# Joining the front, stick-breaking and MLA stages of an encoder block, with the projections of a step in one place

## The chip, the cores and the metric

One Trainium2 chip, all eight NeuronCores, one program. Each core computes 1024 of the 8192 positions; cores 2b and 2b+1 share batch element b. The metric is device time in microseconds of the slowest core.

In the rows, PE is the TensorE matmul, PEld its weight load, DVE the VectorE, ACT the ScalarE, POOL the GpSimd and SP the SyncE; a name with q is that engine's queue of instructions that issue DMAs or wait. PSUM has eight banks: `psA` is banks 0 to 3, `psB` 4 to 7. L303 is line 303 of the kernel.

## What is computed

The reference is one residual block of a hybrid encoder; this is its first half, where the change lies:

```python
h = rmsnorm(x, g_attn_pre)                 # x: (4, 2048, 2048)
proj = h @ w_in
q_sb, k_sb, v_sb, c_q, c_kv, k_rope = jnp.split(proj, split_points, axis=-1)
o_sb = stick_breaking_attention(q_sb, k_sb, v_sb)      # 8 heads x 128, strictly causal
q = rmsnorm(c_q, g_cq) @ w_uq              # 8 heads x (128 + 64 rotary)
kv = rmsnorm(c_kv, g_ckv) @ w_ukv          # 8 heads x (128 keys + 128 values)
o_mla = mla_attention(q_nope, rope(q_rope), k_nope, rope(k_rope), v_mla)
mixed = concat([rmsnorm(o_sb, g_out_sb), rmsnorm(o_mla, g_out_mla)])
x = x + rmsnorm(mixed @ w_o, g_attn_post)
```

Stick-breaking: with z the scaled score, `a[t,s] = sigmoid(z[t,s]) * prod_{s<j<t} (1 - sigmoid(z[t,j]))`, and the output is `a @ v`. The second half (a width-3 convolution over `h @ w_up`, a gated GELU, `w_down`) isn't touched.

## The kernel before

The kernel has stages with a barrier of all five engines behind each; a letter names the functions of a stage (`a_pe`, `a_act` and so on).

**Stage 1 (`a_...`, L232 to L545).** Every core norms all 2048 positions of its batch element and keeps them transposed in `xT` (2048 features x 2048 positions, bf16). x comes as 16 pieces `x_p` of 128 positions and all 2048 features (1 MB) into three buffers `xa`. ACT squares a piece (`square`, L366), PE sums it with a matrix of ones (L273), ACT takes Ln and Exp (L374, L376) for the inverse root, and DVE scales in 16 instructions of 128 columns (`norm`, L491). Four pieces make a batch n of 512 positions. For it PE makes two latent kv products (`ckv`, L303, 16 matmuls each), the key-rotary product (L318) and its pair sum (L330), and ACT and DVE norm and rotate. DVE also computes an angle table per batch (`table`, L470 to L484, of the positions in `tmpi`), ACT its sine (`sine`, L385). `select` (DVE, L494) and `lower` (ACT, L389) pick the core's own 256 of the 512 positions into `xO`. The projections of head 0 (`F0`: K n over 512 positions in L283, V n over 256 in L288, Q over own positions in L294) stand between these; of 16, six stand in batches 0 and 1, three behind batch 3. Then come the latent q products of four groups of own positions with `wcq` (L345, 64 matmuls a group), their norm (DVE, L537), and the other seven projections between them. Ahead of everything PE, ACT and DVE wait for 80 on `s_const`, so for all five constants; SP issues `gp`, `tmpi`, `cbf`, two pieces of x, then `hf`, `sel`, `pairsum`. POOL issues the weights `wckv`, `wkr`, `wk`, `wv` at once, `wcq` and `wq` when all is normed.

**Stage 2, stick-breaking (`b_...`, L623 to L824).** 160 steps, 20 a head. A step t treats two blocks (two chains a and b, one block of 128 keys each) for 258 own columns (256 and a halo of two). PE's order in a step is written out in `b_pe`:

```python
z(t)                                     # scores (L698, mask L700), waits for EZ of step t-1
for u, i in place.get(2 * t, []): unit_mm(u, i)
complete(t - 2)                          # L709
cumulate(t - 1)                          # L717, waits for Ln of step t-1
weigh(t - 2)                             # L727, weighted values, waits for Am
for u, i in place.get(2 * t + 1, []): unit_mm(u, i)
```

ACT makes `EZ` = exp(z) (L758), `EC` = exp of the cumulated sum (L772) of the step before, and `SP` = Ln(EZ + 1) (L778); DVE makes `Am` = EZ x EC (L808). EZ has two buffers, so exp(z) of step t waits for Am of step t-2. Where a chain reaches its last block, DVE copies its output to `ob` (L798) and scales it (L801), ACT squares it (L767); the first `weigh` of the next chain waits for the copy. Between these PE computes the next head's projections: `units` lists them (K, Q, V and the sums of squares SS), `unit_sched` spreads their matmuls by `COST` over the places 0 to 37 of a head's 40, two places a step, and DVE evacuates a unit in the place where it ends (`unit_evac`). Head 7 has only SS. POOL asks for the next `wk`, `wq`, `wv` in `b_pool`, the first of them behind the barrier, SP for the masks `msk`. After the last step one more SS stands behind the loop (L749).

**Stage 3, MLA (`c_...`, L878 to L1053).** SP loads `mskm`, POOL `wuv`, `wuq`, `wuk`. PE first makes 28 units, the prologue: 16 `vm` (2 matmuls of 512), 4 `qn`, 4 `qr` (4 matmuls of 258), 4 `kn` (2 of 512), over four banks of `psB`, evacuated by DVE (L929 to L935). Then come 160 steps with scores (L966, L967), exp (L1008), values and denominators; other units are placed between.

**Memory.** `Arena` gives out SBUF by hand. `wcq`, `wq`, `cqnT` and `qT0` take the memory of the x buffers; stage 2's tiles that of stage 1's temporaries; stage 3's that of `xT`, `wk` and stage 2's tiles. The barriers guard that.

Of the kernel before, what the change touches and what calls it, by code (L numbers as in the profile page):

```python
# [15 lines left out]
D = 2048  # L16
# [74 lines left out]
def build_program():  # L91
# [6 lines left out]
    x_p = din("x_p", [16, 128, 16, 128])  # L98
# [69 lines left out]
    s_const, s_cset = sem("const_loaded"), sem("const_set")  # L168
# [13 lines left out]
    xa = [AR.alloc(f"xa{i}", [128, 16, 128], F32) for i in range(3)]  # L182
    sq = [AR.alloc(f"sq{i}", [128, 16, 128], BF16) for i in range(2)]
    rsb = [AR.alloc(f"rsb{i}", [128, 128], F32) for i in range(2)]
    wkr = AR.alloc("wkr", [128, 16, 128], BF16)
    wckv = AR.alloc("wckv", [128, 16, 256], BF16)
    tmpi = AR.alloc("tmpi", [128, 512], I32)
    tang = AR.alloc("tang", [128, 512], F32)
    tflg = AR.alloc("tflg", [128, 512], F32)
    CS = [AR.alloc(f"CS{i}", [128, 512], F32) for i in range(2)]  # L190
    krt = AR.alloc("krt", [128, 512], F32)
# [4 lines left out]
    s_xa = [sem(f"xa_loaded{i}") for i in range(3)]  # L196
# [11 lines left out]
    sp.dma_start(out=gp[:], in_=gp_d.ap()).then_inc(s_const, 16)  # L208
    sp.dma_start(out=tmpi[:], in_=bass.AP(pos_ctx, 0, [[0, 128], [1, 512]])).then_inc(s_pos, 16)
    sp.dma_start(out=cbf[:], in_=cbf_d.ap()).then_inc(s_const, 16)  # L210
# [5 lines left out]
    FQ = [("K", 2), ("V", 4), ("V", 5)]  # L216
    FQ2 = [("K", 3), ("V", 6), ("V", 7)]
    F0 = []
    for n in range(2):
        F0 += [("K", n), ("V", 2 * n), ("V", 2 * n + 1)]  # L220
    F0 += FQ + FQ2 + [("Q", s) for s in range(4)]


    AR.release("xa0", "xa1", "xa2", "sq0", "sq1")
    wcq = AR.alloc("wcq", [128, 16, 512], BF16)
    wq = AR.alloc("wq", [128, 16, 128], BF16)
    cqnT = AR.alloc("cqnT", [128, 4, 4, CHP], BF16)
    qT = [AR.alloc("qT0", [128, 4, CHP], BF16)]

    def a_sp():  # L230
        def load(p):
            if p >= 3:  # L232
                sp.wait_ge(s_nrm, p - 2)
            sp.dma_start(out=xa[p % 3][:], in_=x_p.ap()[p]).then_inc(s_xa[p % 3], 16)

        load(0)
        load(1)
        sp.dma_start(out=hf[:], in_=hf_d.ap()).then_inc(s_const, 16)
        sp.dma_start(out=sel[:], in_=sel_d.ap()).then_inc(s_const, 16)
        sp.dma_start(out=pairsum[:], in_=psum_d.ap()).then_inc(s_const, 16)  # L240
        for p in range(2, 16):
            load(p)
            if p in (4, 8, 12):
                sp.wait_ge(s_tab, 2 * (p // 4))
                sp.dma_start(out=tmpi[:], in_=bass.AP(pos_ctx, (p // 4) * 512, [[0, 128], [1, 512]])).then_inc(s_pos, 16)

    def a_pool():
        pool.dma_start(out=wckv[:], in_=wckv_d.ap(), max_dma_last_dim=8192).then_inc(s_wckv, 16)
        pool.dma_start(out=wkr[:], in_=wkr_d.ap(), max_dma_last_dim=8192).then_inc(s_wkr, 16)
        pool.dma_start(out=wk[:], in_=wk_d.ap()[0], max_dma_last_dim=8192).then_inc(s_wk, 16)  # L250
        pool.dma_start(out=wv[:], in_=wv_d.ap()[0], max_dma_last_dim=8192).then_inc(s_wv, 16)
        pool.wait_ge(s_nrm, 16)
        pool.wait_ge(s_one, 16)
        pool.dma_start(out=wcq[:], in_=wcq_d.ap(), max_dma_last_dim=8192).then_inc(s_wcq, 16)
        pool.dma_start(out=wq[:], in_=wq_d.ap()[0], max_dma_last_dim=8192).then_inc(s_wq, 16)

# [8 lines left out]
    def a_pe():  # L265
        def ones(p):
            if p >= 16:
                return
            pe.wait_ge(s_sq, p + 1)
            if p >= 2:  # L270
                pe.wait_ge(s_ln, p - 1)
            for k in range(16):
                r = mm(PS(p % 2, 0, 128), cbf[:, ONES, :], sq[p % 2][:, k, :], start=(k == 0), stop=(k == 15))  # L273
            r.then_inc(s_one, 1)
# [22 lines left out]
        def ckv(n, j):  # L297
            pe.wait_ge(s_wckv, 16)
            pe.wait_ge(s_nrm, 4 * n + 4)
# [6 lines left out]
        pe.wait_ge(s_const, 80)  # L306
        for p in range(4):
            ones(p)
        for n in range(4):
            ckv(n, 0)  # L310
            ones(4 * n + 4)
            ckv(n, 1)
            ones(4 * n + 5)
# [6 lines left out]
            ones(4 * n + 6)  # L320
# [5 lines left out]
            if n < 2:  # L326
                first(3 * n)
            ones(4 * n + 7)
            pe.wait_ge(s_krt, n + 1)
            mm(PS(5, 0, 512), pairsum[:], krt[:], start=True, stop=True).then_inc(s_krs, 1)  # L330
            if n < 2:
                first(3 * n + 1)
                first(3 * n + 2)
        for u in (6, 7, 8):
            first(u)
        pe.wait_ge(s_wcq, 16)
        pe.wait_ge(s_ckn, 8)
        pe.wait_ge(s_rs, 16)
        for s in range(4):
# [7 lines left out]
            first((9, 11, 13, 15)[s])  # L347
# [8 lines left out]
            if s < 3:  # L356
                first((10, 12, 14)[s])

    def a_act():
        def square(p):  # L360
            if p >= 16:
                return
            act.wait_ge(s_xa[p % 3], 16 * (p // 3 + 1))
            if p >= 2:
                act.wait_ge(s_one, p - 1)
            act.activation(sq[p % 2][:], xa[p % 3][:], AF.Square).then_inc(s_sq, 1)  # L366

        def rsqrt(p):
            if p >= 16:
                return  # L370
            act.wait_ge(s_one, p + 1)
            if p >= 2:
                act.wait_ge(s_nrm, p - 1)
            act.activation(rsb[p % 2][:], PS(p % 2, 0, 128), AF.Ln, scale=1.0 / D, bias=eps_t[:]).then_inc(s_ln, 1)  # L374
            act.wait_ge(s_ln, p + 1)
            act.activation(rsb[p % 2][:], rsb[p % 2][:], AF.Exp, scale=-0.5).then_inc(s_rs, 1)  # L376
# [1251 lines left out]
```

## Time and profile before

| | us |
|---|---|
| timed runs: median, lowest of 3 | 2102.33, 2101.03 |
| profiled execution | 2095.68 |
| its span on the slowest core (core 6) | 2094.6 |
| spans of the eight cores | 2078.6 to 2094.6 |
| PE, DVE, ACT busy in the span | 1865.8, 810.0, 769.1 |

The kernel has a second half that fills 1030 to 2095 us. Times below are from the start of the span. A chain row gives a start, a duration and what the path that ended last was in; "x16" is a count of instructions; a bracket tells how long the engine had been idle and what released it. A PE duration in the time-ordered view (0.27 us for 258 columns) overlaps with the next matmul's; the distance of two starts is what one costs.

### The profile page before, as it was taken

Reading aid. Unit: us, or ns where it says so; the run is one execution under the profiler, and the core shown is the slowest. Engines: PE = TensorE matmul, PEld = TensorE weight load, DVE = VectorE, ACT = ScalarE, POOL = GpSimd, SP = SyncE. Lnnn points to the kernel's source line nnn. Section 1 sums busy time; section 2 is a strip of 40 time slices with the busy share of each in tenths; the row PEclk is TensorE's granted clock in tenths of the full one; section 3 lists DMA queues with packets and bytes.
Section 4 is the critical chain, followed back from the end, with each engine's and each line's share of the span. In section 5 each row is a group of like instructions: output and inputs, shape, how many; then the busy total and the mean of one; then the engine's idle time right before and its main releaser. Section 6 shows DMA issues by size and latency. Waiting matters only on the chain.

```text
span 2094.6 us, 36903 instructions; the slowest of 8 cores (2078.6 to 2094.6 us)
## 1 busy us (share of the span) xinstructions
PE 1865.8 (89%) x13904; PEld 1329.8 (63%) x13904; DVE 810.0 (39%) x1242; ACT 769.1 (37%) x1252; POOL 96.4 (5%) x185
## 2 busy tenths in 40 slices
PE   0585979999998588998998999999999998999994
PEld 0352857777774266675445888888888886444442
DVE  1785024444444433332565444444444443011032
ACT  1453246666667244554555222222222221011010
POOL 0000000000000000000000000000000010000000
PEclk9997989999999899999999999999999999999997
DMA  6443040211110453002334444344344454744445
GB/s 133 125 132 71 1 74 12 41 21 32 21 22 1 81 94 54 8 8 74 109 121 125 77 82 71 72 81 81 65 78 82 74 94 94 133 78 74 81 121 181
DMA packets 39467, 155.99 MB, mean 74 GB/s; under 512 B 4344, under 2 KB 5752, under 8 KB 34808
## 3 DMA queue, kind: packets, MB, share of 16 engines
q0 software_dynamic: 28048, 97.00, 26.9%
q1 hardware_dynamic: 11248, 56.62, 8.7%
q8 instruction: 117, 1.92, 0.4%
q14 instruction: 54, 0.44, 0.1%
HBM read 233.83 MB, written 16.78 MB: 120 GB/s over the span
## 4 chain that ended last, share of the span: by engine, by line
PE 76%; ACT 6%; DMA 6%; DVE 6%; issue 4%; SPq 0%; DVEq 0%; ACTq 0%; POOL 0%; POOLq 0%
PE psA L1332 14%; PE psB L1332 14%; PE psA L1447 6%; PE psB L1447 5%; PE psB L656 4%; PE psB L661 4%; DMA out<-xo 3%; PE psA L1130 2%; PE psB L658 2%; PE psA L1132 2%; DVE Am L808 2%; DVE xT L491 2%; PE psB L288 1%; DMA pairsum_s<-pairsum 1%; ACT EC L772 1%
## 5 line engine op out<-in xcount | busy, mean ns | idle before, releaser
L1332 PE MATMUL psA<-h2T,wu 128*128 128x258 bf16 x2752 | 309.7, 273 | 0.6 <-DVE Y L1367 0.6
L1332 PE MATMUL psB<-h2T,wu 128*128 128x258 bf16 x2752 | 309.7, 273 | 0.0
L1332 PEld LDWEIGHTS psA<-h2T,wu 128*128 128x128 bf16 x2752 | 269.2, 98 | 34.3 <-issue 0.9
L1332 PEld LDWEIGHTS psB<-h2T,wu 128*128 128x128 bf16 x2752 | 269.3, 98 | 33.5
L808 DVE TENSOR_TENSOR Am<-EZ,EC 128x516 bf16<-128x516 f32 x160 | 111.5, 697 | 233.8 <-ACT EC L772 233.8
L1343 ACT ACTIVATE A<-psB,gp_s 128x1032 f32<-128x1032 f32 x44 | 53.4, 1213 | 253.0 <-PE psB L1332 250.6
L1008 ACT ACTIVATE Pm<-psA 128x516 bf16<-128x516 f32 x160 | 95.6, 597 | 137.9 <-PE psA L967 68.5
L1343 ACT ACTIVATE A<-psA,gp_s 128x1032 f32<-128x1032 f32 x44 | 53.3, 1211 | 213.2 <-PE psA L1332 209.4
L1359 DVE SCALAR_TENSOR_TENSOR A<-psB,gp_s,A 128x1024 f32<-128x1024 f32 x44 | 56.5, 1283 | 186.2 <-ACT A L1343 186.2
L758 ACT ACTIVATE EZ<-psA 128x516 f32<-128x516 f32 x160 | 96.0, 600 | 86.9 <-DVE Am L808 66.7
L1447 PE MATMUL psA<-wdp,G 128*128 128x512 bf16 x528 | 122.1, 385 | 5.9 <-DVEq L165 5.9
L656 PE MATMUL psB<-xT,wk 128*128 128x512 bf16 x448 | 118.5, 385 | 3.7 <-DMA wk<-wk_p 2.6
L772 ACT ACTIVATE EC<-psA 128x516 f32<-128x516 f32 x160 | 95.7, 598 | 64.6 <-PE psA L717 64.4
L1447 PE MATMUL psB<-wdp,G 128*128 128x512 bf16 x528 | 119.3, 379 | 0.0
L1359 DVE SCALAR_TENSOR_TENSOR A<-psA,gp_s,A 128x1024 f32<-128x1024 f32 x44 | 56.5, 1284 | 136.0 <-ACT A L1343 136.0
L1466 ACT ACTIVATE junkF<-psA 128x512 bf16<-128x512 f32 x16 | 9.6, 597 | 247.6 <-PE psA L1447 216.6
L778 ACT ACTIVATE SP<-EZ 128x516 bf16<-128x516 f32 x160 | 100.4, 627 | 0.1
L661 PE MATMUL psB<-wv,xT 128*128 128x256 bf16 x768 | 99.4, 272 | 0.0
L1447 PEld LDWEIGHTS psA<-wdp,G 128*128 128x128 bf16 x528 | 52.2, 99 | 70.3 <-issue 9.8
L1447 PEld LDWEIGHTS psB<-wdp,G 128*128 128x128 bf16 x528 | 51.7, 98 | 62.3
L1478 DVE TENSOR_TENSOR y<-psA,gfp_b 128x512 f32<-128x512 f32 x12 | 8.3, 692 | 214.1 <-ACT junkF L1466 214.1
L698 PE MATMUL psA<-qT,kT 128*128 128x258 bf16 x320 | 69.8, 274 | 16.3 <-DMA msk<-msb 9.2
(225 smaller groups left out, 2794.6 us busy)
## 6 DMA issues: line engine op xcount, KB each, us to landing
wu<-wup_p POOLq DMA_DIRECT2D x88, 512.0 KB, 7.0
wdp<-wdn_p POOLq DMA_DIRECT2D x44, 512.0 KB, 5.3
xa<-x_p SPq DMA_DIRECT2D x16, 1024.0 KB, 6.1
wo<-w_o POOLq DMA_DIRECT2D x4, 2048.0 KB, 15.2
xr<-x_own SPq DMA_DIRECT2D x8, 1024.0 KB, 7.7
x1s<-yv SPq DMA_DIRECT2D x8, 1024.0 KB, 4.8
xo<-x1s SPq DMA_DIRECT2D x16, 512.0 KB, 4.9
out<-xo SPq DMA_DIRECT2D x16, 512.0 KB, 5.6
```

Source lines behind the costliest of these rows:

```text
L656: r = mm(PS(b, 0, 512), wk[:, i, :], xT[:, i, n * 512:(n + 1) * 512], start=(i == 0), stop=(i == 15))
L661: r = mm(PS(b, 256 * (i // 16), 256 * (i // 16) + 256), xT[:, k, t * 128:(t + 1) * 128], wv[:, k, :], start=(k == 0), stop=(k == 15))
L698: r = mm(PS(c, 0, CH), kT[h % 2][:, kb * 128:(kb + 1) * 128], qT[h % 2][:, s, 0:CH], start=True, stop=(mi is None))
L758: act.activation(EZ[t % 2][:], psA[:, 0:2, 0:CH], AF.Exp).then_inc(s_ez, 1)
L772: act.activation(EC[:], psA[:, 2:4, 0:CH], AF.Exp).then_inc(s_ec, 1)
L778: act.activation(SPt[t % 2][:], EZ[t % 2][:], AF.Ln, bias=1.0).then_inc(s_spl, 1)
L808: dve.tensor_tensor(Am[i % 2][:], EZ[i % 2][:], EC[:], ALU.mult).then_inc(s_am, 1)
L1008: act.activation(Pm[t % 3][:], psA[:, b:b + 2, 0:CH], AF.Exp, scale=SC_ML).then_inc(s_p, 1)
L1332: r = mm(PS(4 * hh + s, 0, CH), wu[i][hh][:, k, :], h2T[:, k, s, 0:CH], start=(k == 0), stop=(k == 15))
L1343: act.activation(A0[hh][:, :, 0:CH], PST(4 * hh)[:, :, 0:CH], AF.Identity, scale=gp[:, CW2 + col:CW2 + col + 1], bias=gp[:, CB + col:CB + ...
L1359: dve.scalar_tensor_tensor(A1[hh][:], U[:, :, 1:257], gp[:, CW1 + col:CW1 + col + 1], A0[hh][:, :, 2:CH], ALU.mult, ALU.add).then_inc(s_t1, 1)
L1447: r = mm(PS(tb, 0, 512), G[:, c, tb * 128:(tb + 1) * 128], wdp[cc][:, q, :], start=(c == 0), stop=(c == NCT - 1))
```

## The change

Stages 1, 2 and 3 lose the barriers between them and are tied by semaphores. In stage 1:

- x comes as 32 pieces `x_p` of 256 positions and 512 features (0.5 MB) into seven buffers `xa`; four pieces make a group g of 256 positions, two groups a batch. Squares are four of 1024 elements a group (four buffers `sq`), sums accumulate over the four, norming has 16 instructions of 256 columns a group.
- `gp`, `cbf`, `hf` have semaphores of their own; `sel` and `pairsum` are issued behind x piece 3 and waited for later; `hf` is issued last. POOL waits for x piece 2 ahead of `wckv`, `wkr` and for the first norming ahead of `wk`, `wv`.
- DVE's table of the next batch and `select` stand behind both norms of the batch; ACT's `lower` behind the sine. SP waits for the table ahead of the eight pieces of a batch from batch 1 on (as `tmpi` is loaded there).
- Batch 2 gets its three head-0 projections too; the last seven go behind the latent sums (`F0_CQ`).
- `msk` and the head-1 weights `wk`, `wv`, `wq` are loaded in stage 1, each when its last reader is done.

In stage 2: `| 1` puts all matmuls of a step's units in the place behind `weigh`; EZ has three buffers; head 7 gets the 28 prologue units of stage 3, two a step from step 5 on, evacuated from banks 6 and 7 by DVE; their weights are asked for when the last Q of head 6 is projected. In stage 3: the last SS is a unit of head 0; PE waits for all units, the last EZ and EC and the last copies ahead of its first scores; `wo` loads wait for the last unit of stage 2.

```diff
-    x_p = din("x_p", [16, 128, 16, 128])
+    x_p = din("x_p", [32, 128, 4, 256])
...
-    F0 += FQ + FQ2 + [("Q", s) for s in range(4)]
+    F0_CQ = [[("K", 3), ("V", 6)], [("Q", 0), ("V", 7)], [("Q", 1)], [("Q", 2), ("Q", 3)]]
...
+        for p in range(8):
             load(p)
-            if p in (4, 8, 12):
-                sp.wait_ge(s_tab, 2 * (p // 4))
-                sp.dma_start(out=tmpi[:], in_=bass.AP(pos_ctx, (p // 4) * 512, [[0, 128], [1, 512]])).then_inc(s_pos, 16)
+            if p == 3:
+                sp.dma_start(out=sel[:], in_=sel_d.ap()).then_inc(s_const, 16)
+                sp.dma_start(out=pairsum[:], in_=psum_d.ap()).then_inc(s_const, 16)
+        for n in range(1, 4):
+            sp.wait_ge(s_tab, 2 * n)
+            sp.dma_start(out=tmpi[:], in_=bass.AP(pos_ctx, n * 512, [[0, 128], [1, 512]])).then_inc(s_pos, 16)
+            for p in range(8 * n, 8 * n + 8):
+                load(p)
+        sp.dma_start(out=hf[:], in_=hf_d.ap()).then_inc(s_hf, 16)
+        sp.wait_ge(s_nrm, 32)
+        sp.wait_ge(s_one, 32)
+        sp.dma_start(out=msk[:], in_=msb_d.ap()).then_inc(s_msk, 16)
...
     def a_pool():
+        pool.wait_ge(s_xa[2], 16)
         pool.dma_start(out=wckv[:], in_=wckv_d.ap(), max_dma_last_dim=8192).then_inc(s_wckv, 16)
         pool.dma_start(out=wkr[:], in_=wkr_d.ap(), max_dma_last_dim=8192).then_inc(s_wkr, 16)
+        pool.wait_ge(s_nrm, 1)
...
-        pool.wait_ge(s_nrm, 16)
-        pool.wait_ge(s_one, 16)
+        pool.wait_ge(s_nrm, 32)
+        pool.wait_ge(s_one, 32)
         pool.dma_start(out=wcq[:], in_=wcq_d.ap(), max_dma_last_dim=8192).then_inc(s_wcq, 16)
...
         for n in range(4):
-            ckv(n, 0)
-            ones(4 * n + 4)
-            ckv(n, 1)
-            ones(4 * n + 5)
+            g = 2 * n + 2
+            for q in range(4):
+                ones(g, q)
+            ckv(n, 0)
+            ckv(n, 1)
...
         for n in range(4):
-            table(n + 1)
-            norm(4 * n + 4)
-            select(n)
-            norm(4 * n + 5)
+            g = 2 * n + 2
+            norm(g)
...
-            norm(4 * n + 7)
+            norm(g + 1)
+            table(n + 1)
+            select(n)
...
-    barrier()
...
-    EZ = [AR.alloc(f"EZ{i}", [128, 2, CH], F32) for i in range(2)]
+    EZ = [AR.alloc(f"EZ{i}", [128, 2, CH], F32) for i in range(3)]
...
             units += [(h, "SS", h - 1)]
+            units += [(h, "vm", n) for n in range(16)] + [(h, kind, n) for kind in ("qn", "qr", "kn") for n in range(4)]
...
                     if h == 7:
-                        q = 10 + i // 4
+                        q = 10 + j | 1
                     else:
-                        q = min(39, int(done / total * 37.999))
+                        q = min(39, int(done / total * 37.999)) | 1
...
+        pe.wait_ge(s_f0e, len(F0))
+        pe.wait_ge(s_cqn, 16)
         for t in range(NT + 2):
...
     def b_act():
+        act.wait_ge(s_cso, 4)
+        act.wait_ge(s_cqn, 16)
...
-                if t >= 2:
-                    act.wait_ge(s_am, t - 1)
-                act.activation(EZ[t % 2][:], psA[:, 0:2, 0:CH], AF.Exp).then_inc(s_ez, 1)
+                if t >= 3:
+                    act.wait_ge(s_am, t - 2)
+                act.activation(EZ[t % 3][:], psA[:, 0:2, 0:CH], AF.Exp).then_inc(s_ez, 1)
...
     def c_pe():
-        for u in range(NP):
-            if u >= 4:
-                pe.wait_ge(s_mue, u - 3)
-            munit_mm(u, pro_bank(u))
         pe.wait_ge(s_mml, 16)
+        pe.wait_ge(s_pje, len(units))
+        pe.wait_ge(s_ez, NT)
+        pe.wait_ge(s_ec, NT)
+        for c in range(2):
+            pe.wait_ge(s_oc[c], 16)
```

## Rows read from the trace of the kernel before

**Rows 1.** The page: its header, and the granted clock in 40 slices.

```profile
span 2094.6 us, 36903 instructions; the slowest of 8 cores (2078.6 to 2094.6 us)
...
PEclk9997989999999899999999999999999999999997
```

**Rows 2.** Busy time by stretch: engine busy us (instructions), granted clock, DMA share, GB/s.

```profile
160.00:180.00 20.00, 4.74 (x28) 2.46 (x24) 17.52 (x47) 9.12 (x11) 0.00 (x0) 0.63 0.11 46
260.00:280.00 20.00, 8.20 (x44) 4.62 (x42) 1.67 (x4) 2.90 (x6) 1.78 (x3) 0.69 0.59 100
330.00:385.00 55.00, 54.48 (x436) 41.59 (x435) 23.50 (x43) 35.06 (x64) 1.06 (x2) 1.00 0.12 20
...
700.00:720.00 20.00, 4.76 (x20) 1.97 (x21) 4.38 (x11) 0.75 (x2) 3.92 (x7) 0.53 0.79 136
```

**Rows 3.** The chain of waits, 0 to 290 us: start, us, what.

```profile
8.08 29.75 DMA pairsum_s<-pairsum
...
73.26 5.24 PE psA L303 x16
...
109.79 3.45 PE psA L303 x16
...
122.17 3.61 ACT xO L389
...
146.40 3.45 PE psA L303 x16
...
181.73 9.09 PE psA L303 x32
...
266.50 9.11 DMA wk<-wk_p
```

**Rows 4.** Instructions in order, first 60 us, and one group of stage 1.

```profile
38.01 0.55 DVE L473 TENSOR_SCALAR tang<-tmpi,gp_s 128x512 f32<-128x512 int32 x1 [38.01 <-DMA pairsum_s<-pairsum]
...
43.69 1.28 ACT L385 ACT_TABLE_LOAD   x1 [43.69 <-DVE tang L484]
...
45.52 3.69 ACT L366 ACTIVATE sq<-xa 128x2048 bf16<-128x2048 f32 x2
...
L423 ACT ACTIVATE rbk<-psB,eps_t 128x512 f32<-128x512 f32 x4 | 2.7, 671 | 0.0
```

**Rows 5.** Instructions in order of time, around the border to stage 2.

```profile
264.22 1.67 DVE L537 SCALAR_TENSOR_TENSOR cqnT<-psA,gp_s,rbk 128x258 bf16<-128x258 f32 x4 [9.66 <-ACT rbk L454]
...
285.67 0.27 PE L698 MATMUL psA<-qT,kT 128*128 128x258 bf16 x1
```

**Rows 6.** DMA issues of the page: KB each, median us to landing.

```profile
xa<-x_p SPq DMA_DIRECT2D x16, 1024.0 KB, 6.1
...
wcq<-wcq_p POOLq DMA_DIRECT2D x1, 2048.0 KB, 18.2
...
gp_s<-gp SPq DMA_DIRECT2D x1, 196.0 KB, 2.8
```

**Rows 7.** Instructions in order of time, one step of head 4.

```profile
559.99 0.63 ACT L778 ACTIVATE SP<-EZ 128x516 bf16<-128x516 f32 x1
...
561.79 0.39 PE L717 MATMUL psA<-SP,cbf_s 128*128 128x258 bf16 x2
```

**Rows 8.** Who waited for whom, 285 to 605 us: us, times, longest.

```profile
PE psA L698 <- ACT EZ L758: 1.6, 5, 0.5
```

**Rows 9.** Instructions in order of time, two steps of head 7.

```profile
672.21 0.60 ACT L758 ACTIVATE EZ<-psA 128x516 f32<-128x516 f32 x1 [0.34 <-DVE Am L808]
...
674.26 0.60 ACT L758 ACTIVATE EZ<-psA 128x516 f32<-128x516 f32 x1 [0.44 <-DVE Am L808]
```

**Rows 10.** Instructions in order of time, around the border to stage 3.

```profile
700.03 0.76 DVE L798 COPY ob<-psB 128x258 f32<-128x258 f32 x2 [0.77 <-PE psB L727]
...
721.93 6.07 DVE L935 CAST vm<-psB 128x512 bf16<-128x512 f32 x10 [0.16 <-PE psB L914]
...
733.79 0.27 PE L966 MATMUL psA<-qn,kn 128*128 128x258 bf16 x1 [1.46 <-DVE kn L933]
```

More of the change, by code:

```diff
@@ L265, in a_pe, with ones @@
     def a_pe():
-        def ones(p):
-            if p >= 16:
+        def ones(g, q):
+            if g >= 8:
                 return
+            p = 4 * g + q
             pe.wait_ge(s_sq, p + 1)
[L270 to L273, printed above, removed]
+            if q == 0 and g >= 2:
+                pe.wait_ge(s_ln, g - 1)
+            for k in range(4):
+                r = mm(PS(g % 2, 0, 256), cbf[:, ONES, :], sq[p % 4][:, k, :], start=(q == 0 and k == 0), stop=(q == 3 and k == 3))
             r.then_inc(s_one, 1)
@@ L319, in a_pe @@
             r.then_inc(s_kr, 1)
-            ones(4 * n + 6)
+            for q in range(4):
+                ones(g + 1, q)
             pe.wait_ge(s_cks, 2 * n + 2)
@@ L355, in a_pe, with square, rsqrt @@
             r.then_inc(s_cql, 1)
-            if s < 3:
-                first((10, 12, 14)[s])
+            for _ in F0_CQ[s]:
+                first(u)
+                u += 1
     def a_act():
-        def square(p):
-            if p >= 16:
+        def square(g):
+            if g >= 8:
                 return
[L363 to L369, printed above, removed]
-                return
[L371 to L376, printed above, removed]
+            for p in range(4 * g, 4 * g + 4):
+                act.wait_ge(s_xa[p % NXA], 16 * (p // NXA + 1))
+                if p >= 4:
+                    act.wait_ge(s_one, p - 3)
+                act.activation(sq[p % 4][:], xa[p % NXA][:], AF.Square).then_inc(s_sq, 1)
+        def rsqrt(g):
+            if g >= 8:
+                return
+            act.wait_ge(s_one, 4 * g + 4)
+            if g >= 2:
+                act.wait_ge(s_nrm, 4 * (g - 1))
+            act.activation(rsb[g % 2][:], PS(g % 2, 0, 256), AF.Ln, scale=1.0 / D, bias=eps_t[:]).then_inc(s_ln, 1)
+            act.wait_ge(s_ln, g + 1)
+            act.activation(rsb[g % 2][:], rsb[g % 2][:], AF.Exp, scale=-0.5).then_inc(s_rs, 1)
         def sine(n):
@@ L433, in a_act @@
             sine(n + 1)
-            if n < 2:
+            lower(n)
+            square(g + 2)
+            if n < 3:
                 first(3 * n + 1)
                 first(3 * n + 2)
-        for u in (6, 7, 8):
-            first(u)
+        u = 9
         for s in range(4):
@@ L544, in build_program @@
     a_dve()
[L545 to L546 removed]
+    AR.release("wcq", "rsb0", "rsb1", "tmpi", "tang", "tflg", "CS0", "CS1", "CSh", "krt", "sqk", "rbk")
     kT.append(AR.alloc("kT1", [128, S], BF16))
@@ L1026, in c_dve @@
     def c_dve():
-        for u in range(NP):
-            munit_evac(u, pro_bank(u))
         for t in range(NT + 4):
```

298 lines of the change are left out of this document (157 added, 141 removed).

## The prediction

> **What bounds the kernel now.** I read the page first, then the busy time by stretch, the chain of waits, and the instructions in order of time around each border between stages. The page [rows 1] gives a span of 2094.6 us and a granted clock of 9 tenths or more in all but four of its 40 slices (7 tenths in the 4th and the last). The stretches say the rest [rows 2]: PE is busy 99% in the midst of the stick-breaking stage, 24% at 160 and at 700 us, and 41% at 260 us. So there are three places to win: the front of stage 1, the border to stage 2 (near 270 us), the border to stage 3 (near 700 us). The chain of waits [rows 3] shows the front: a transfer of `pairsum`, issued at 8.08, lands 29.75 us later, and one semaphore for all constants holds DVE, ACT and PE until then; the first latent matmul (call its start C0) comes at 73.26. The next three batches of 512 positions start at 109.79, 146.40 and 181.73, one every 36 us. At 266.50 the chain is a weight transfer of 9.11 us, because `wk` of the next head is asked for only behind the barrier.
>
> The profiled execution took 2095.68 us around that span; the timed runs have a median of 2102.33, so 6.7 more. I make the sum on the profiled execution and take the same difference off the median.
>
> **Change, part 1: the front of stage 1.** x comes in 32 pieces of 0.5 MB with seven buffers, constants have semaphores of their own, and the weights wait for the third piece. 1 MB of x lands in 6.1 us and the 0.19 MB of `gp` in 2.8 [rows 6]; a line through the two gives an estimate of 2 us of latency and 4.1 us per MB, so 2 us per new piece. Pieces 0 to 3 (the first group of 256 columns) are there at 14 to 15 us. The angle table takes 38.01 to 43.65 or so, 5.6 us [rows 4], needs only `gp` and the positions now, so it ends near 11; table load and sine (1.28 + 0.63) end at 13. The squares are four of 1024 elements, about half of 1.85 each [rows 4], so 3.7 a group: done at 17. Summing, Ln and Exp with a table load take 2.5 us: 19. Norming a group is 16 instructions of 256 columns; at 258 columns four took 1.67 us [rows 5], so 6.7 a group: 26. Group 1 follows at 37. But PE also wants group 2 squared before the first latent matmul, and its last piece needs a buffer that norming of group 1 frees at 32; with the 3 MB of weights and 6 MB of x in flight it lands near 40. C0 = 43. Gain so far 30 us. Bounds: 36 if the pieces come with no contention, 55 at the pace of the first transfers here (some 6.5 MB by 37.8 us, so 5.5 us per MB, for 9 MB).
>
> **Part 2: the batches.** In a batch nearly all is on one chain now. PE: two latent and one key-rotary product of 16 matmuls, 3 x 3.45 [rows 3]; the ones of the second group, 16 of 256 columns at half of 3.45 / 16, 0.11, so 1.75; the latent sum 0.45. ACT: Ln and Exp of 512, 0.67 each [rows 4]. DVE: two latent norms of 0.7, the norm of the second group 6.7, then the table of the next batch 5.6, which used to come ahead of the norms. Together 28 us. Then it forks. ACT does sine 1.9, the lower half of own positions 3.61 [rows 3], four squares 3.7 [rows 4]. SP waits for the table too (`tmpi` is free only then) and has the next batch of x behind that wait: 0.25 MB of positions and 2 MB, about 10.5 us. So x decides: 28 + 10.5 + 1.5 for the last square and its sums = 40. PE meanwhile has only two value products (7 us) and idles some 10 us, and it may come back at the lower of its two clocks. The trace: in the stretch from 160 to 180, where PE was busy for 4.74 of 20 us, the granted clock was 0.63, so 1.2 GHz for most of it [rows 2]; the product at 73.26, behind waits, took 5.24; those at 109.79 and 146.40, behind 9 us of work, took 3.45; the 32 at 181.73 took 9.09 instead of 6.9 [rows 3]. I take 5.24, so 42 a batch.
> By the Trainium skill ("TensorE: Matmul & The Clock Gate", section "Loop structure matters more than you think") waits inside a loop leave PE cold and the matmuls behind them run at the lower clock, which speaks against this order of work; by it a batch is 42, by the full-speed rows 40, and stage 2 begins 5 us earlier.
> The fourth batch waits for no square: it starts 27 us behind the third. C3 = 43 + 2 x 42 + 27 = 154, where it was 181.73. The gain of the front is 28 now.
>
> **Part 3: the end of stage 1.** `wcq` shares memory with the x buffers, so it is asked for when norming ends (24 us behind C2 = 127, so 151), lands 18.2 us later [rows 6], plus 2 for the masks that go on SP at the same moment: 171.5. The three head-0 projections that covered this before are now in the third batch, so PE idles some 8 us here. Then 4 x 64 matmuls at 0.11 (28.2), four times 1.0 for squares and sums, K 3.45, two V 7.0, four Q 7.1: 49.8. Last, evacuation and the first scores: stage 2 starts at 222. Its second `wk` was asked for behind the fourth K, 45 us ahead; mask and barrier are gone. Before, the step whose scores start at 285.67 [rows 5] is the fourth; three steps of 2.7 back, an undisturbed start would have been 277.7. Gain of parts 1 to 3: 55.7. Bounds 38 and 70.
>
> **Part 4: a step of stick-breaking.** The share (K 64 x 0.216, Q 64 and V 128 x 0.11, sums 0.6: 35.5 us a head over the 19 of 20 steps that have one, so 1.87; heads 0 to 5) moves wholly behind the weighted values; EZ gets a third buffer. PE was busy 54.48 of 55 us and waited for EZ 1.6 us in 320 [rows 2, 8], so nothing is to be won in these heads. What is late next: the cumulative sum now stands 0.66 us behind the step's start. Before, Ln ended at 560.62 and the sum began at 561.79 [rows 7]. In the new order EZ, EC and Ln follow at 0.7, 1.2 and 1.7 and end at 2.3 of a step of 2.85, so 1.2 us of air. One thing loses: where a chain ends, the values wait for DVE to copy the old output (two copies 0.76 [rows 10]), and an evacuation of 0.7 from the share just ended can stand ahead of it; the half share that covered it is gone. One such step per head, 0.4 us: 3 us. In heads 6 and 7 the steps take 2.05 (672.21 to 674.26, ACT held by Am [rows 9]); Ln, 0.28, sum 0.38, 0.15, EC, 0.48 give 1.93, or PE's 2.0 in head 6: 2 us won. Head 7 also takes the 28 units of the MLA prologue, two a step, 0.86 us on PE that idles there, and 0.7 + 2 x 0.61 us on DVE [rows 10], which is about the step itself. Part 4: 1 lost; bounds 12 lost, 5 won.
>
> **Part 5: the border to stage 3.** Before, the copy of the last weighted values ends at 700.79, the first MLA scores start at 733.79 [rows 10]: barrier, a weight transfer, 28 units. All are in head 7 or ahead; scores can start at 701. Gain 32.8; bounds 27 and 34 (the wait for the small weights in head 7 may cost some). The units leave stage 3 untouched, and behind it nothing changes.
>
> Sum: 55.7 - 1 + 32.8 = 87.5. Profiled execution 2095.7 - 87.5 = 2008; beside the timed runs 2102.3 - 87.5 = 2015.
>
> **Rivals.**
> A: the front is bound by transfers. For it: 16 DMA engines were busy 79% around 700 us with only 2.7 MB moved (136 GB/s over 20 us) [rows 2], and pairsum's 29.75 us. Against: 1 MB of x lands in 6.1 in the midst of stage 1. Then C0 is 55 and a batch 48 (x for two groups at 16 us instead of 10): stage 2 starts 24 us later, 2039.
> B: the joints close better: batches at 38 (ACT's branch, full clock), C0 36, end of stage 1 16 us earlier: 1999.
> C: small stalls in each step with a share (133 of them) eat half: 0.35 us each, as when DVE's evacuation of 0.7 stood ahead of the old output's copy half the time: 47 us, 2062, within 2%. Against: only three steps a head end a chain.
> D, the other side: the share becomes serial with ACT. Then a step is 0.44 of scores, 0.14, EZ, EC and Ln 1.6, 0.28, sums and values 0.66, share 1.87: 5.0 instead of 2.85, 133 times: 2015 + 286 = 2301. It decides where Ln of a step isn't ready when PE returns to the sum of the next; it is slower than before from 0.66 us a step. For it: ACT works 1.85 us in a row and PE now gives it scores once a step. Against: the sum uses Ln of the step before, so all 1.87 us of share lie in between.
> E: the change doesn't join what it says: a wait at the border (all `units` evacuated, `cqn`) falls late. These waits are for work that ended 1 us before; no more than 3 us, 2018.
>
> **How the numbers follow.** Forecast 0.72, A 0.14, B 0.08, C 0.04, D 0.02 (E lies inside the forecast). The forecast's own range is 2000 to 2032; with most of A and B it is 1996 to 2041. Faster by over 2% means under 2060, which is also what a measurement of this kernel tells from no change: forecast, A and B, 0.94; C 0.04; D 0.02.
>
> **What would show it.** C0 at 36 to 50, three further latent products 42, 42 and 27 apart with the last square waiting for x; `wcq` landing near 171 with PE idle before it; scores of stick-breaking from 222; heads 0 to 5 at the same length; no `psB` prologue behind 700 us of the old time, MLA scores within 2 us of the last copy. The forecast is wrong if PE waits in the middle of stick-breaking for Ln or for the output's copy by over 0.3 us a step, or if stage 2 begins behind 240.

## The result, and the profile after

The changed kernel runs in 0.9692 of the time before (95% interval 0.965 to 0.9733), 3.1% faster. Both kernels have executions in which one die of the chip is slower; the ratio, and every time below, is of executions without that. The changed kernel's profiled execution took 2036.73 us, where the one before took 2095.68. I had forecast 87.5 us; 59 came between the two profiled executions. The page's header, PE's busy time and the granted clock in 40 slices:

```profile
span 2035.7 us, 36567 instructions; the slowest of 8 cores (2029.9 to 2035.7 us)
...
PE 1857.9 (91%) x13776; PEld 1322.2 (65%) x13776; DVE 791.9 (39%) x1118; ACT 759.1 (37%) x1252; POOL 96.3 (5%) x185
...
PEclk7788999999999999999999999999999999999997
```

Against [rows 1]: the span is 58.9 us shorter. PE's busy time hardly moved (1865.8 before), so what went is idle time. The first four slices of the clock, 9, 9, 9, 7 before, now read 7, 7, 8, 8: PE starts sooner and works in bits. The 6th and the 14th, where the two later borders lay, read 8 before and 9 now.

The chain of waits of the kernel after, 0 to 260 us, which answers to [rows 3] (start, us, what; L323 are the latent products, L367 those with `wcq`; it was read in two windows that meet at 150 us, so the row at 142.69 has only 28 of its 32 products):

```profile
3.38 12.43 DMA xa<-x_p
...
17.09 0.96 ACT sq L389
...
26.28 9.78 DMA xa<-x_p
...
41.34 10.03 DMA xa<-x_p
...
53.72 8.42 PE psA L323 x32
...
84.57 1.20 SPq L241
...
85.86 9.64 DMA xa<-x_p
...
97.84 8.54 PE psA L323 x32
...
142.69 7.45 PE psA L323 x28
...
167.09 19.61 DMA wcq<-wcq_p
...
187.16 10.14 PE psA L367 x64
```

The reader is to see two things. Ahead of the first latent product at 53.7 a transfer of x stands three times, with 12.4, 9.8 and 10.0 us. And each batch begins the same way: SP issues the positions (84.57), x takes 9.6 us more, the products start at 97.84, 44 us behind the last batch. The 32 products take 8.3 to 8.5 us instead of the 6.9 of full speed; the granted clock in them is 0.81 to 0.84, as PE had been nearly idle just before. `wcq` is asked for at 167.09 and lands 19.6 us later.

The border to stage 3, instructions in order of time, as [rows 10]:

```profile
676.56 0.76 DVE L870 COPY ob<-psB 128x258 f32<-128x258 f32 x2 [0.77 <-PE psB L800]
...
677.47 0.27 PE L1005 MATMUL psA<-qn,kn 128*128 128x258 bf16 x1 [1.15 <-DVE ob L870]
...
677.99 0.17 DVE L884 COPY sqhH<-sqh 128x8 bf16<-128x8 bf16 x1
```

The first scores (677.47) start 0.15 us behind the last copy; before it was 33.0 us.

Where the 58.9 us come from, by three marks that both kernels have: the copy of the halo columns that DVE makes once a head (L812 before, L884 after), and the first MLA scores.

| stretch | before | after | gain | forecast |
|---|---|---|---|---|
| start to the halo copy of head 0 | 341.2 | 306.2 | 35.0 | 55.7 |
| to the halo copy of head 7 | 360.2 | 371.8 | -11.5 | -1 |
| to the first MLA scores | 32.3 | -0.5 | 32.8 | 32.8 |
| to the end | 1360.8 | 1358.2 | 2.6 | 0 |

The last line is no effect of the change that I can show: in the kernels below it lies between 1356.5 and 1363.9 with nothing changed there. The table is of the slowest core of each kernel. The first scores of stick-breaking start between 234.6 and 242.3 us on the eight cores of the changed kernel (mean 238.6), and the stretch before the MLA scores took 28.2 to 32.3 us before; so in these two rows a difference of 2 or 3 us between kernels is no more than that between cores of one kernel. Stage 2 hardly varies: 360.2 to 360.7 us before.

Stage 2 is longer by nearly the 12 us that I had given as the worst bound. From halo copy to halo copy, heads 1 to 4 take 57.0 to 57.6 us where they took 55.4 to 56.3, head 6 44.5 (43.2), head 7 42.3 (40.0). What PE waited for from 250 to 590 us (us in all, times, longest), as [rows 8]:

```profile
PE psB L713 <- DVE ssq L759: 4.8, 5, 1.0
PE psA L771 <- ACT EZ L830: 1.7, 6, 0.5
PE psA L790 <- ACT SP L850: 1.5, 6, 0.2
PE psB L800 <- DVE ob L870: 1.4, 6, 0.2
```

Before, only the wait for EZ (1.6) and 0.9 us without a releaser were there. New are the sums `ssq`, the Ln and the old output's copy. The largest, step 5 of head 2, in order of time:

```profile
370.35 1.24 PE L713 MATMUL psB<-xT,wk 128*128 128x512 bf16 x5
...
371.43 0.34 PE L728 MATMUL psB<-cbf_s,sqh 128*128 128x2 bf16 x8
...
371.70 0.17 PE L730 MATMUL psB<-cbf_s,sqhH 128*8 128x2 bf16 x1
371.87 0.69 DVE L740 CAST kT<-psB 128x512 bf16<-128x512 f32 x1
...
372.55 0.14 DVE L759 TENSOR_TENSOR ssq<-psB,ssq 8x1 f32<-8x1 f32 x1
...
372.81 0.38 PE L713 MATMUL psB<-xT,wk 128*128 128x512 bf16 x1 [0.95 <-DVE ssq L759]
```

K 2 of the next head ends near 371.4, the nine tiny matmuls of the sums SS take 0.36 us, and K 3 wants the bank that K 2 had: DVE comes to K 2's evacuation only behind an Am and ends it at 372.56, and PE has waited 0.95 us when K 3 starts. With the projections in two places, the scores or the weighted values of a step stood in this gap.

Head 7, DVE in order of time:

```profile
643.14 0.70 DVE L880 TENSOR_TENSOR Am<-EZ,EC 128x516 bf16<-128x516 f32 x1 [0.84 <-ACT EC L844]
643.75 1.28 DVE L748 CAST vm<-psB 128x512 bf16<-128x512 f32 x2
644.95 0.69 DVE L880 TENSOR_TENSOR Am<-EZ,EC 128x516 bf16<-128x516 f32 x1
```

Two evacuations of the MLA prologue (1.28 us) and one Am (0.6 until the next starts) make 1.9 us of DVE's work a step, in steps of 1.8 to 2.6 us. Where the units are `vm`, DVE goes through every second step without a pause and is idle 0.6 to 0.8 us in the others, until EC is there.

### The profile page after: what moved, and what is told of

The parts are those of the page before. It is cut to its first block, busy times and chain, and to the rows that moved or that the text cites. A ratio compares the mean times of both kernels' runs of the same rounds, so it can differ in the third digit from the quotient of the medians.

```text
span 2035.7 us, 36567 instructions; the slowest of 8 cores (2029.9 to 2035.7 us)
## 1 busy us (share of the span) xinstructions
PE 1857.9 (91%) x13776; PEld 1322.2 (65%) x13776; DVE 791.9 (39%) x1118; ACT 759.1 (37%) x1252; POOL 96.3 (5%) x185
## 3 DMA queue, kind: packets, MB, share of 16 engines
q0 software_dynamic: 28048, 97.00, 28.2%
## 4 chain that ended last, share of the span: by engine, by line
PE 80%; DMA 7%; DVE 4%; ACT 4%; issue 3%; SPq 0%; DVEq 0%; ACTq 0%; POOLq 0%
PE psA L1369 15%; PE psB L1369 15%; PE psA L1484 6%; PE psB L1484 6%; PE psB L713 5%; PE psB L718 4%; DMA xa<-x_p 3%; PE psB L715 2%; DMA out<-xo 2%; PE psA L1166 2%; PE psA L1168 2%; PE psB L800 2%; PE psA L790 2%; PE psA L367 2%; PE psA L771 1%
## 5 line engine op out<-in xcount | busy, mean ns | idle before, releaser
L880 DVE TENSOR_TENSOR Am<-EZ,EC 128x516 bf16<-128x516 f32 x160 | 111.4, 696 | 238.8 <-ACT EC L844 238.6
L1380 ACT ACTIVATE A<-psB,gp_s 128x1032 f32<-128x1032 f32 x44 | 53.5, 1215 | 252.5 <-PE psB L1369 250.2
L1380 ACT ACTIVATE A<-psA,gp_s 128x1032 f32<-128x1032 f32 x44 | 53.5, 1215 | 211.8 <-PE psA L1369 209.6
L713 PE MATMUL psB<-xT,wk 128*128 128x512 bf16 x448 | 107.5, 378 | 6.5 <-DVE ssq L759 6.5
L718 PE MATMUL psB<-wv,xT 128*128 128x256 bf16 x768 | 91.6, 272 | 0.0
L293 PE MATMUL psA<-sq,cbf_s 128*128 128x256 bf16 x128 | 25.3, 352 | 72.3 <-ACT sq L389 72.2
```

The lines of the kernel that those rows point to most:

```text
L713: r = mm(PS(b, 0, 512), wk[:, i, :], xT[:, i, n * 512:(n + 1) * 512], start=(i == 0), stop=(i == 15))
L718: r = mm(PS(b, 256 * (i // 16), 256 * (i // 16) + 256), xT[:, k, t * 128:(t + 1) * 128], wv[:, k, :], start=(k == 0), stop=(k == 15))
L880: dve.tensor_tensor(Am[i % 2][:], EZ[i % 3][:], EC[:], ALU.mult).then_inc(s_am, 1)
L1380: act.activation(A0[hh][:, :, 0:CH], PST(4 * hh)[:, :, 0:CH], AF.Identity, scale=gp[:, CW2 + col:CW2 + col + 1], bias=gp[:, CB + col:CB + ...
```

## The experiments

Times of marks are from one profiled execution each, of its slowest core. "Stage 2" is from the halo copy of head 0 to that of head 7. A ratio is given where a kernel has several executions that count; the others have one each: e2_ss 2031.39 us, e3_h7 2040.82, e4_bar 2051.37, e5_xfirst 2023.14, e6_wlate 2032.42 and e7_wcq4 2038.60, where the changed kernel has 2036.73 and 2036.95; e9_ez3 2087.97 and e10_placed 2115.46, where the kernel before has between 2089 and 2108. Their verdicts rest on the marks.

### 1. The placement undone: e1_split

```diff
-                        q = min(39, int(done / total * 37.999)) | 1
+                        q = min(39, int(done / total * 37.999))
```

> The changed kernel with one edit undone: in heads 0 to 6 a step's projections stand in both places again, behind the scores and behind the weighted values. Theory P (the placement costs time: PE meets the waits for the copy of the old output and for the second last unit's evacuation with nothing in between): heads 1 to 5 fall from 57.3 us to 55.0 to 55.6, head 6 from 44.9 to 43 or so, and with them stage 2 by 10 us. Rival Q (the longer heads come from the lost barrier, the third EZ buffer or loads beside): heads stay at 57.3.

Heads 1 to 5 took 55.3, 55.8, 55.5, 56.0 and 53.7 us (after: 57.0, 57.4, 57.2, 57.6, 55.7), head 6 42.4, head 7 42.4; stage 2 360.9 instead of 371.8. The ratio to the kernel before is 0.963 (0.9579 to 0.968). PE's waits from 250 to 590 us, the same view as above:

```profile
PE psA L771 <- ACT EZ L830: 1.9, 6, 0.5
PE psB L713 <- issue: 0.9, 5, 0.2
```

The waits for the sums, for Ln and for the copy are gone. P holds: the placement alone costs 11 us, nearly two a head. Stage 2 is 360.6 to 360.9 us on all eight cores, 371.7 to 373.5 in the changed kernel.

### 2. Only the sums elsewhere: e2_ss

```diff
-            done = 0.0
+            done, lo = 0.0, 0
...
-                        q = min(39, int(done / total * 37.999)) | 1
+                        q = max(lo, min(39, int(done / total * 37.999)) | 1)
+                        if u[1] == "SS":
+                            q = lo - 1 if i else q + 1
+                            lo = q + 1
```

> The changed kernel; only the nine sums of squares (SS) of heads 1 to 6 go to the place behind the next step's scores, so that K 3 starts behind that step's weighted values. If PE's wait of 0.95 us at K 3 comes from K 2's evacuation standing just ahead of it, the step with SS falls from 3.57 to 2.9 and a head from 57.3 to 56.6; if the wait is for something else on DVE, nothing changes.

Heads 1 to 4 took 56.1, 56.6, 56.4 and 56.7 us, 0.8 to 0.9 less each, head 6 43.6: stage 2 366.5. So the bank of K 2 behind the short unit is half of what the placement costs in a head. PE's waits of 4.8 us for it are gone; those for Ln (1.5) and for the copy (1.4 in six heads) are still there. They are part of the other half, and the rest of it no list of waits shows: the wait for EZ is as long with the placement as without.

### 3. The placement on the kernel before: e10_placed

The one line of experiment 1, the other way, in the kernel before.

> The kernel before with one edit: the projections of heads 0 to 6 all behind the weighted values, two EZ buffers, barriers and head 7 as they were. Theory P (placement alone costs): heads 1 to 5 go from 55.6 to 57.3 to 58, stage 2 gets 8 to 13 us longer, the kernel slower by 0.5%. Rival (it costs only together with the joined stages): 55.6.

Heads 1 to 5 took 58.0, 57.3, 57.0, 57.3 and 55.8 us, head 6 46.9, and stage 2 372.9 instead of 360.2: 12.6 more. On the five cores where head 6 took 45.2 or 45.3 (experiment 5 tells why), stage 2 took 371.2 to 371.4, so 11 more. PE waits 4.8 us for the sums here too. The cost needs neither the joined stages nor the third buffer.

### 4. The third EZ buffer on the kernel before: e9_ez3

```diff
-    EZ = [AR.alloc(f"EZ{i}", [128, 2, CH], F32) for i in range(2)]
+    EZ = [AR.alloc(f"EZ{i}", [128, 2, CH], F32) for i in range(3)]
...
-                if t >= 2:
-                    act.wait_ge(s_am, t - 1)
+                if t >= 3:
+                    act.wait_ge(s_am, t - 2)
...
```

> The kernel before with a third buffer for EZ and nothing else. Theory (scalar waits for Am only where PE leaves air): the last step of heads 0 to 5 falls from 2.05 to 1.5 us, heads 6 and 7 from 43.2 and 40.0 to 42 and 38.5, stage 2 is 4 to 6 us shorter. Rival (the loop of Ln, cumulative sum and EC holds the step, the buffer gives nothing): under 1 us.

Heads 1 to 4 stayed at 55.4 to 56.0 us, head 6 took 42.3 (43.2 before), head 7 37.9 (40.0); stage 2 is 3.7 us shorter, a little less than expected. Two steps of head 7, ACT in order of time, as [rows 9]:

```profile
681.02 0.59 ACT L758 ACTIVATE EZ<-psA 128x516 f32<-128x516 f32 x1
...
682.92 0.59 ACT L758 ACTIVATE EZ<-psA 128x516 f32<-128x516 f32 x1
```

1.90 us a step, where it was 2.05, and EZ waits for nothing. So the buffer gives what the sum of 1.93 said, 2.1 us in head 7 and 0.9 in head 6. In the others it gives 0.3 (head 1) and 0.4 (head 5), next to the 0.55 in each that I had expected, or nothing. With 37.9 as the length of head 7 without the prologue, the 28 units cost 4.4 us there (42.3 after), against 18.1 from the first of them to the scores before (715.69 to 733.79); ahead of that first one PE had waited 13.35 us for the transfer of `wuv`.

### 5. The prologue spread in head 7: e3_h7

```diff
-                        q = 10 + j | 1
+                        q = 10 + j
```

> The changed kernel; only the 28 prologue units of head 7 are spread one to a place, behind the scores and behind the weighted values, instead of two behind the values. Head 7 takes 42.3 us from the last-but-one to the last halo copy, 2.3 more than before. Theory P (two evacuations in a row behind the share hold Am back): 40.5 to 41. Rival (the load of DVE, 28 evacuations of 0.4 to 0.7 us, is the bound wherever they stand): 42 to 43.

Head 7 took 41.5 us, 0.8 less; head 6, which the line doesn't touch, 46.2 instead of 44.5. Neither theory was met. The other length of head 6 isn't the edit's. Both lengths stand side by side in each kernel that keeps SS in the place of the change: after the change three of the eight cores have 46.1 and five 44.5, here five have 46.1 or 46.2 and three 44.5. What tells them apart is the granted clock. Core 0 of the changed kernel (46.1), then core 1 (44.5), PE in order of time and a stretch of 6 us (PE busy us first, the granted clock third from the end):

```profile
601.49 0.38 PE L713 MATMUL psB<-xT,wk 128*128 128x512 bf16 x1 [1.80 <-DVE ssq L759]
600.00:606.00 6.00, 4.51 (x20) 2.68 (x21) 2.05 (x5) 2.13 (x5) 0.00 (x0) 0.72 0.00 0
...
606.74 0.38 PE L713 MATMUL psB<-xT,wk 128*128 128x512 bf16 x1 [1.76 <-DVE ssq L759]
605.00:611.00 6.00, 4.26 (x28) 2.69 (x29) 2.41 (x6) 3.70 (x8) 0.00 (x0) 1.00 0.00 0
```

In head 6 the wait of K 3 behind the sums is 1.8 us long, on every core of the seven kernels with this placement (the changed one, experiments 5 to 9, and experiment 3). Just behind it the clock falls to 1.2 GHz for a moment on 27 of these 56 cores, and these are the ones with the longer head 6, by 1.6 or 1.7 us. Where the sums or all projections stand elsewhere, PE has no such wait there, the clock stays at 1.00 through head 6 on all cores of the other seven kernels, and head 6 has one length in each, 42.4 with the placement undone. So the same stall of the placement has a second price, which falls on some cores of one execution and not on others; which ones is not shown.

### 6. Both barriers back: e4_bar

```diff
     a_dve()
+    barrier()
...
     b_dve()
+    barrier()
```

> The changed kernel with both barriers back, weights and units left where the change puts them. Theory J (the gain at the borders comes from weights asked for early and from the 28 units in head 7, not from the barriers): 2 to 5 us slower than the changed kernel, and the gap between the last copy and the first MLA scores stays under 3 us. Rival (the barriers themselves hold the engines): 10 us or more slower.

The first MLA scores come at 686.9, 9.4 us later (10.6 in the mean of the eight cores); 6.6 are there at the halo copy of head 0, 1.2 come in the heads (head 6 took 46.2 on this core, the clock of experiment 5) and 1.6 between the last copy and the scores. The execution took 14.6 us more; 5.2 of that lie behind the first MLA scores of the slowest core, 0.7 in the mean of the cores. So J, which had 2 to 5 us, is wrong for the first border, and right for the second; of the whole the rival's 10 us is nearer. The border to stage 2, in order of time:

```profile
240.89 0.55 POOL L274 DMA_DIRECT2D wq<-wq_p  x1 [21.66 <-PE psB L314]
...
246.99 0.37 PE L772 MATMUL psA<-qT,kT 128*128 128x258 bf16 x1 [6.65 <-POOLq L165]
```

POOL issues `wq` at 240.89, and PE is released by POOL's arrival at the barrier, 5.5 us later: a barrier behind a DMA issue waits for more than the 0.55 us of the issue. On the other cores it is 5.4 to 6.5 us. Before the change POOL had issued nothing for 83 us there, and it went on at 266.50, 0.6 us behind DVE's last instruction (265.89). Loading early and keeping the barrier would have lost part of the gain. At the second border most is due to the moved units: 1.7 us from copy to scores with a barrier, 33.0 before.

### 7. x ahead of the table: e5_xfirst

```diff
         for n in range(1, 4):
+            for p in range(8 * n, 8 * n + 4):
+                load(p)
             sp.wait_ge(s_tab, 2 * n)
...
-            for p in range(8 * n, 8 * n + 8):
+            for p in range(8 * n + 4, 8 * n + 8):
                 load(p)
```

> The changed kernel; only SP's order is changed: the first four x pieces of batches 1 to 3 are issued ahead of the wait for the angle table and the positions. Theory X (the batch waits for x behind the table: 9.6 us from the issue at 84.6 us to the landing at 95.5): ACT's branch is next, table end 30.8 + sine 1.9 + lower half 3.6 + squares 3.8 + sums 0.5, so the products of batches 1 and 2 start 40.5 us apart instead of 44.1 and 44.8, and stick-breaking starts 7 to 8 us earlier. Rival (transfers are slow because the eight cores load at once, wherever they are issued): 43 or more apart.

```profile
25.82 8.30 DMA xa<-x_p
...
39.40 8.50 DMA xa<-x_p
...
50.25 8.55 PE psA L325 x32
...
81.70 3.69 ACT xO L414
...
86.60 3.74 PE psA L295 x16
90.34 7.29 PE psA L325 x32
...
129.66 8.11 PE psA L325 x32
```

In this chain (0 to 150 us) the products start at 50.25, 90.3 and 129.7, 40.1 and 39.3 apart, and ACT's lower half `xO` (81.70) stands where the transfer was. X holds. Stick-breaking starts at 228.9 instead of 242.3 (226.6 instead of 238.6 in the mean of the cores), of which 3.5 us come from the first batch and 9.5 from the next two; I had expected 7 to 8 in all.

### 8. Later weights: e6_wlate

```diff
-        pool.wait_ge(s_nrm, 1)
+        pool.wait_ge(s_nrm, 5)
```

> The changed kernel; only wk and wv of head 0 wait for the fifth normed piece instead of the first. Theory (the 3 MB of weights share the DMA engines with x pieces 7 to 11, whose 10 us each stand twice in the chain ahead of the first latent product at 53.7): it starts at 48 to 50. Rival (a piece takes 10 us because of the other cores' reads, or the later weights only move the load to the next piece): 52 to 54.

```profile
25.46 7.23 DMA xa<-x_p
...
37.97 5.31 DMA xa<-x_p
...
48.62 11.40 DMA xa<-x_p
...
80.24 9.75 DMA xa<-x_p
...
92.34 8.68 PE psA L323 x32
```

The first product starts at 45.4 us (53.5 after), more than expected: the transfers in the chain take 7.2 and 5.3 us where they took 9.8 and 10.0. POOL now asks for `wk` and `wv` at 38.44 and 38.95, where it was 26.73 and 27.25, so the first of the two is over before them and the second is issued 0.5 us ahead of them. On all eight cores the first product is earlier, at 43.8 to 46.6 where it was 53.0 to 54.3: that is what the early load of the weights cost. But the next transfer takes 11.4, beside `wv`, and the second batch starts at 92.1, 46.7 behind the first. Stick-breaking starts 7.1 us earlier (7.5 in the mean).

### 9. wcq in quarters: e7_wcq4

```diff
+        for i in range(4):
+            pool.dma_start(out=wcq[:, 4 * i:4 * i + 4, :], in_=wcq_d.ap()[:, 4 * i:4 * i + 4, :], max_dma_last_dim=8192).then_inc(s_wcq4[i], 16)
...
+            if s == 0:
+                for i in range(4):
+                    pe.wait_ge(s_wcq4[i], 16)
+                    for j in range(4):
+                        for k in range(4 * i, 4 * i + 4):
...
```

> The changed kernel; only wcq is loaded in four quarters of its rows with a semaphore each, and the first group's products go through them quarter by quarter. Theory (the 19.6 us landing of wcq is on the path): products start at 174 instead of 187, the group ends near 190 instead of 197.3, and stick-breaking starts 7 us earlier. Rival (something else, as the pair sum and the norms of batch 3, is as late): 3 us or less.

```profile
182.07 2.04 PE L355 MATMUL psB<-krt,pairsum_s 128*128 128x512 f32 x2 [2.54 <-DVE krt L558]
...
184.34 9.25 PE L369 MATMUL psA<-xO,wcq 128*128 128x258 bf16 x64 [0.23 <-issue]
```

The products begin at 184.3, not at 174, and stick-breaking 3.7 us earlier on the slowest core, but in the mean of the eight cores only 1.3 (237.3 instead of 238.6, with 5 us and more between cores of one kernel). The rival was nearer: PE's own order holds it, at the pair sum of batch 3 (182.07), which waited 2.5 us for DVE. The landing of 19.6 us is in the chain, but hardly later than that.

### 10. Together: e8_all, e11_all_h7, e12_sel

e8_all has the edits of experiments 1, 7, 8 and 9, e11_all_h7 also that of 5.

> The changed kernel with four edits together: projections of heads 0 to 6 in both places of a step, x ahead of the table wait, wk and wv of head 0 at the fifth normed piece, wcq in quarters. If the savings found one by one add up (placement 11.1 us, x first 13.5, later weights 7, quarters 4, the last three in part the same wait): 25 to 32 us less than the changed kernel up to the first MLA scores, so those at 646 to 652 instead of 677.5, and a ratio to the kernel before of 0.955 to 0.96. Rival (later weights collide with x of batch 1 again, as when tried alone, and quarters give nothing once x is early): 20 to 24 us.

> As e8_all, and the prologue units of head 7 one to a place. When tried alone this made head 7 0.8 us shorter and head 6, which it doesn't touch, 1.6 longer. If head 6's length there only follows from how PE and ScalarE stand at its start (44.5 or 46.2 with the placement of the change), then here head 6 stays at 42.4 and head 7 is 1 us shorter; if the edit itself does it, head 6 is longer again.

e8_all: ratio 0.9554 (0.9541 to 0.9567), MLA scores at 649.8, 27.7 us earlier than after the change. The batches start at 45.6, 90.9, 129.8 and 154.6, where e5_xfirst had 50.0, 90.1, 129.4 and 154.5: later weights give nothing once x comes first, as the rival said, though the sum of the others (11.1 + 13.5, and 2.6 for the quarters on top of x first, 228.9 to 226.3) still makes 27.2. e11_all_h7: ratio 0.9552 (0.9535 to 0.9569); head 6 42.4, head 7 41.3 instead of 42.1. Here the edit does what it was made for and head 6 stays, on all eight cores.

e12_sel adds one thing more:

```diff
             table(n + 1)
-            select(n)
+            if n == 3:
+                select(2)
+            if n != 2:
+                select(n)
```

> As e11_all_h7, and DVE picks the own positions of batch 2 behind the rotary product of batch 3 instead of ahead of it (4.5 us stood there while PE waited for the pair sum). Theory (with wcq in quarters the first group's products wait for DVE's order, not for the weights): they start at 168 to 170 instead of 172.2, stick-breaking 2 to 4 us earlier than 225.8. Rival (the landing of the quarters, asked for at 152, holds them anyway): the products begin earlier but take longer, stick-breaking within 1 us of 225.8.

```profile
167.80 1.02 PE L357 MATMUL psB<-krt,pairsum_s 128*128 128x512 f32 x2
...
172.78 8.87 PE L371 MATMUL psA<-xO,wcq 128*128 128x258 bf16 x64 [3.97 <-DVE ckvnT L563]
```

The pair sum moved from 169.96 to 167.80, and nothing else: the products start at 172.78 (172.23 without), now behind DVE's latent norms of batch 3, and stick-breaking at 226.7. The result is the rival's, the reason is neither's: a third wait ends at the same time. Ratio 0.9559 (0.9531 to 0.9587). The three kernels of this part can't be told apart by their times, and all are faster than both kernels of the comparison.

## Why the prediction was right and wrong

- **Direction and place.** The three borders were the right places, and the sum 2015 against about 2037 (0.9692 of 2102.33) erred by 22 us, a quarter of the gain. Between the profiled executions, which the table adds up, it erred by 28.6: 20.7 up to the halo copy of head 0, 10.5 in part 4, less 2.6 at the end. The steps that failed are the time of x's transfers ahead of the first product (part 1), 4.6 us at the end of stage 1 (part 3), mostly PE's clock, and the stall of the placement (part 4), priced at nothing. The 35.0 of parts 1 to 3 lie below their own bound of 38, and two of my signs of being wrong came: C0 outside 36 to 50, and stage 2 from 242.3, behind 240.
- **Part 1, C0: 43, measured 53.5.** The order of the steps was right (twice a transfer that waits for a buffer that norming frees). Mis-sized is the transfer: I took latency and pace from pieces that came alone, 2 us each and some 7 us in flight for the ones that matter; they took 9.8 and 10.0. e6_wlate shows the reason: with `wk` and `wv` (3 MB) asked for 12 us later they took 7.2 and 5.3. Rival A's C0 of 55 was the better number, and my own sentence on weights in flight the one I should have priced, since a transfer of 29.75 us stood in [rows 3].
- **Part 2, the batches: 42, 42, 27, measured 44.1, 44.8, 25.3.** The mechanism was right: x behind the table, shown by e5_xfirst. I had 10.5 us for it; from the issue to the landing it was 9.6 to 10.9. ACT's branch as the next one, 40.5 expected and 40.1 and 39.3 measured, was right too. PE came back late and slow: 32 products in 8.3 to 8.5 us. Three stretches of stage 1 after the change (PE busy us first, the granted clock third from the end):

```profile
20.00:40.00 20.00, 5.63 (x25) 2.51 (x24) 6.83 (x18) 7.85 (x10) 1.23 (x2) 0.65 1.00 174
40.00:60.00 20.00, 10.32 (x39) 4.52 (x40) 11.05 (x29) 6.05 (x8) 0.00 (x0) 0.58 0.81 233
80.00:100.00 20.00, 6.20 (x22) 2.76 (x23) 8.36 (x13) 12.63 (x12) 0.00 (x0) 0.60 0.60 197
```

PE was busy for 5.6 to 10.3 of 20 us in each, and most of the time was granted 1.2 GHz. By the rule of the Trainium skill that I had weighed ("TensorE: Matmul & The Clock Gate", section "Loop structure matters more than you think") long waits between matmuls leave PE cold and the next ones run at the lower clock. The trace agrees, with 0.58 to 0.65 in these stretches.
- **Part 3, the end: `wcq` landed and the products began at 187.2 (171.5), 49.8 + 0.7 against 55.1.** All of the 15.7 us come from parts 1 and 2, as the third batch began at 142.5 instead of 127; the landing itself was 19.6, with 20.2 expected. The tail lacks 3 us for the first group at a granted clock of 0.70 (10.14 for 64 products instead of 7.04); squares and sums took 1.3 a group (197.3 to 198.62) instead of 1.0.
- **Part 4: 1 lost, measured 11.5.** This is the step that failed in kind; the others failed in size. I saw the missing cover where a chain ends (0.4 us a head, measured 0.23) and priced nothing for the other place with the same fault: a short unit between two long ones. With a block of projections in one piece, unit u + 2 follows unit u by the length of unit u + 1 alone, here 0.36 us, while K 2's evacuation ends 1.1 us behind K 2. It costs 0.8 to 0.9 a head (e2_ss), and in head 6, where the wait is 1.8 us, on some cores 1.7 more by the clock behind it. That the placement is the cause of all 11 us is shown by e1_split and e10_placed; how the other half divides is not.
- **The third buffer and head 7.** The 1.93 us were right (1.90, e9_ez3) and are worth 3.0 us in heads 6 and 7 of the kernel before; after the change the placement ate them in head 6, and the 28 units in head 7. I had said DVE's load there was about the step and priced nothing; 1.9 us of work in a step of 1.9 is that, and the units cost 4.4 us. 0.8 of these went when the units were spread (e3_h7); for the rest no run shows a cause.
- **Part 5: 32.8, measured 32.8.** The mechanism was right and the wait for the small weights didn't come. That the decimal is right is luck: the stretch before was 32.3 us on this core and 28.2 to 32.2 on the other seven.
- **Rivals.** A's sum of 2039 is the nearest to the measured time, but only in part for its reason: transfers held C0 as it said (55, measured 53.5), its batches of 48 took 44 to 45 and were held by the order of issue (e5_xfirst), and the 10.5 us that part 4 lost aren't in it. B did not come. D did not come: no step became serial. E's waits at the border are small: the first scores come 0.7 us behind the last product of stage 1 (241.6 to 242.3). C named the right place with 0.35 us a step and half the forecast lost; it was 0.08 in the mean (11.1 over 133), about half of it in one step a head.

## What to carry to other kernels

Work that fills gaps should be spread over the gaps: in one block over two banks each unit's bank is wanted again after the length of one unit, and here the shortest unit set the stall. Before a load is put early, ask what else is in flight then: the same 0.5 MB took 5 or 10 us. When a wait is removed, look for the one that ends 1 or 2 us before it; at the end of stage 1 there were three, and two edits that each removed one gave 1 to 4 us and nothing. And compare all cores before a difference of 2 us is called an effect: head 6 changed by 1.7 us from one core to the next of one kernel.

## What I had not expected

A barrier just behind a DMA issue of POOL held PE until 5.5 us after that issue had been dispatched (240.89 to 246.99 in e4_bar), while the issue itself counts 0.55 us. A single line of placement changed a head by 1.7 us with all engines' work the same: PE's waits sum to 9.4 us in six heads, 2.8 with the placement undone, so they show 6.6 of the 9.0 us that these heads lost. And a wait of 1.8 us in the midst of dense work was followed by the lower clock on half of the cores.
